# Three inverse root factors moved behind the matmuls, and rows and first weights split in the preceding stage, in a hybrid decoder step

### What does this kernel compute?

```python
def rmsnorm(x, g):
    return x * lax.rsqrt(jnp.mean(x * x, -1, keepdims=True) + EPS) * g
def swiglu(h, wg, wu, wd):
    return (jax.nn.silu(h @ wg) * (h @ wu)) @ wd
...
x = x + even_mixer(rmsnorm(x, norm_mix[0]))          # ends in concat(...) @ w_out_even
x = x + swiglu(rmsnorm(x, norm_ffn[0]), wg0, wu0, wd0)
x = x + odd_mixer(rmsnorm(x, norm_mix[1]))           # begins with h @ w_in_odd: u, z, xbc, dt
x = x + swiglu(rmsnorm(x, norm_ffn[1]), wg1, wu1, wd1)
```

### What was edited?

The rows that enter the three projections carry the gain but not the inverse root; that factor is multiplied in behind the matmuls. In a feed-forward stage it is applied to G's banks before the SiLU and once more to the SiLU's result, which is then multiplied with U's banks. In the odd projection VectorE applies it as it takes each third out of PSUM, where ScalarE copied before. Rounding, low parts, squares and their sums of seven of the eight blocks, and the split of the first weights, stand in the stage ahead. The factor is made by three matmuls with ones, a square root over 128 x 1056 and a reciprocal over 128 x 1056. The last D weights go into the rooms of G and U. The diff is cut to its core.

```diff
+            f = ffn_rooms(g, 0, even)
+            f.norm = deferred_norm(g, 2, "n1")
+            stage_project_out(g, f, ins["w_out_even"][0], "oe", reload=True)
+            f.next = deferred_norm(g, 1, "n2")
+            f.next_weight = ins["w_in_odd"][0][:, ODD_XBC:ODD_XBC + P]
...
+        low_in = g.hl
         block = st.enter_context(nc.Block())
...
                              weight[:, m * P:(m + 1) * P].rearrange("(k p) n -> p k n", p=P)
...
+                if m in (2, 3):
+                    kind = "GU"[m - 2]
...
                 if m >= 2:
                     pe.wait_ge(added, m - 1)
+                if m == KD - 1:
+                    for k in range(KD):
+                        last = one(m, wh, low_in, k, k == 0, False)
+                    last.then_inc(low_read, 1)
...
-                    cols = slice(k * P, (k + 1) * P)
-                    last = split_passes(g, pe, 4 * (m % 2), wh[:, m % 2, cols], wl[:, m % 2, cols], g.hh[:, k, :],
-                                        g.hl[:, k, :], k == 0, k == KD - 1)
+                    one(m, wh, high_in, k, k == 0 and m < KD - 1, False)
+                    if m < KD - 1:
+                        one(m, wh, low_in, k, False, False)
...
             for m in range(1, KD):
                 high(m)
+                if m in (3, 4):
+                    kind = "GU"[m - 3]
...
                     act.wait_ge(added, m - 1)
-                    square(act, m - 2)
-            for m in range(KD - 2, KD):
-                act.wait_ge(added, m + 1)
-                square(act, m)
+                    norm.high(act, m - 2)
...
                 if k == 0:
                     low(0)
             low(1)
             for m in range(KD):
...
@@ -1872,22 +1907,38 @@
                     low(m + 2)
                 xv = g.xt[:, m, :].rearrange("p (c n) -> p c n", c=3)
                 dve.tensor_tensor(xv, g.ps[:, 4 * (m % 2):4 * (m % 2) + 3, 0:THIRD], xv, ALU.add).then_inc(added, 1)
...
-                    add_square(dve, m - 1)
-            add_square(dve, KD - 1)
...
+def deferred_norm(g, which, tag):
...
+    def high(act, k):
+        act.activation(g.hh[:, k, :], g.xt[:, k, :], ACT.Copy, scale=gain[:, k:k + 1]).then_inc(n.rounded, 1)
+    def low(dve, k):
+        dve.wait_ge(n.rounded, k + 1)
+        dve.scalar_tensor_tensor(out=g.hl[:, k, :], in0=g.xt[:, k, :], scalar=gain[:, k:k + 1],
+                                 in1=g.hh[:, k, :].bitcast(F32), op0=ALU.mult, op1=ALU.subtract).then_inc(n.lowered, 1)
...
+    def sums(pe, total):
+        pe.wait_ge(summed, KD)
+        for b, (lo, hi) in enumerate(((0, 512), (512, 1024), (1024, T))):
+            last = pe.matmul(g.ps[:, 5 + b, 0:hi - lo], g.c("ones"), total[:, lo:hi], start=True, stop=True)
         last.then_inc(spread_out, 1)
...
+    def root(act, to, eps):
+        replicated = bass.AP(g.ps[:, 5, 0:1].tensor, g.ps[:, 5, 0:1].offset, [list(g.ps[:, 5, 0:1].ap[0]), [1, T]])
+        act.wait_ge(n.eps_set, 1)
+        act.wait_ge(spread_out, 1)
+        act.activation(to, replicated, ACT.Sqrt, scale=1.0 / D, bias=eps).then_inc(rooted, 1)
+    def invert(dve, to, root_of):
+        dve.wait_ge(rooted, 1)
+        dve.reciprocal(to, root_of).then_inc(n.inverted, 1)
...
+                kind = "GU"[half]
+                sp.wait_ge(split[kind], 2 * CHUNKS)
+                src = source["D"][(CHUNKS - 1) * 2 * P:CHUNKS * 2 * P, half * 512:(half + 1) * 512]
+                sp.dma_start(raw[kind].rearrange("p (k n) -> p k n", k=2), src.rearrange("(k p) n -> p k n", p=P)
+                             ).then_inc(raw_in[kind], 16)
...
+            def hidden_first():
+                pe.wait_ge(split["G"], 1)
+                for k in range(KD):
+                    pe.wait_ge(norm.rounded, k + 1)
+                    one("G", wh, g.hh, k, k == 0, False)
+                    one("G", wl, g.hh, k, False, False)
+                norm.sums(pe, total)
+                for k in range(KD):
+                    pe.wait_ge(norm.lowered, k + 1)
+                    last = one("G", wh, g.hl, k, False, k == KD - 1)
+                last.then_inc(made["G"], 1)
...
+                room = "GU"[half] if tail else "D"
+                pe.wait_ge(split[room], 2 * CHUNKS + 1 if tail else 2 * c - 1 + half)
...
-                        pe.wait_ge((silu, joined)[m], 2 * c + half + 1)
+                        pe.wait_ge((lifted, joined)[m], 2 * c + half + 1)
...
+                        if at(c, 0) and half == 0 and n == 0:
...
+                        if at(c, 0) and half == 0:
+                            pe.wait_ge(norm.rooted, 1)
...
+                        elif at(c, 0) or at(c, 1):
+                            pe.wait_ge((lifted, joined)[n], 2 * c + half)
...
             def activate(f, first=False):
-                act.wait_ge(made["G"], f + 1)
+                act.wait_ge(lifted, f + 1)
                 if not first:
                     act.wait_ge(joined, f)
-                act.activation(thirds(gate), g.ps[:, 0:3, 0:THIRD], ACT.Silu).then_inc(silu, 1)
+                act.activation(gate, lift_to, ACT.Silu).then_inc(silu, 1)
...
+            norm.high(act, KD - 1)
+            norm.square(act, KD - 1, squares)
+            norm.root(act, root, eps[:, :])
...
+            if following:
+                high("D", 2 * CHUNKS - 2)
+                act.wait_ge(scaled, 2 * CHUNKS)
+                act.wait_ge(hid_low, 2 * CHUNKS)
+                for k in range(KD - 1):
+                    act.wait_ge(added, 8 * CHUNKS - 7 + k)
+                    following.high(act, k)
+                    if k < KD - 2:
+                        following.square(act, k, squares)
...
+            def lift(f, first=False):
+                dve.wait_ge(made["G"], f + 1)
+                if first:
+                    dve.wait_ge(norm.inverted, 1)
+                else:
+                    dve.wait_ge(silu, f)
+                dve.tensor_tensor(thirds(lift_to), g.ps[:, 0:3, 0:THIRD], thirds(inverse), ALU.mult).then_inc(lifted, 1)
+            def scale(f):
+                dve.wait_ge(silu, f + 1)
+                dve.tensor_tensor(gate, gate, inverse, ALU.mult).then_inc(scaled, 1)
             def join(f, first=False):
-                dve.wait_ge(silu, f + 1)
+                dve.wait_ge(scaled, f + 1)
...
                     low("D", 2 * c - 2)
+                lift(2 * c, first=at(c, 0))
                 low("G", 2 * c + 1)
+                scale(2 * c)
                 join(2 * c, first=at(c, 0))
                 low("U", 2 * c + 1)
                 hid(par, 0, 2 * c)
                 if not at(c, 0):
                     add(c, 0)
                     low("D", 2 * c - 1)
-                if not final:
-                    low("G", 2 * c + 2)
+                lift(2 * c + 1)
+                low("G", 2 * c + 2)
+                scale(2 * c + 1)
                 join(2 * c + 1)
                 if not final:
                     low("U", 2 * c + 2)
                 hid(par, 1, 2 * c + 1)
...
+            norm.low(dve, 5)
+            norm.low(dve, 6)
+            norm.add(dve, KD - 2, squares, total)
+            norm.low(dve, 7)
+            norm.add(dve, KD - 1, squares, total)
+            norm.invert(dve, inverse, root)
...
+            low("D", 2 * CHUNKS - 2)
+            add_one(CHUNKS, 0, 0)
+            add_one(CHUNKS, 0, 1)
+            dve.wait_ge(made["U"], 2 * CHUNKS)
+            following.low(dve, 0)
+            add_one(CHUNKS, 0, 2)
+            following.low(dve, 1)
+            add_one(CHUNKS, 0, 3)
+            following.low(dve, 2)
+            following.add(dve, 0, squares, total)
+            add_one(CHUNKS, 1, 0)
+            following.low(dve, 3)
+            add_one(CHUNKS, 1, 1)
+            following.add(dve, 1, squares, total)
+            add_one(CHUNKS, 1, 2)
+            following.low(dve, 4)
+            following.add(dve, 2, squares, total)
+            add_one(CHUNKS, 1, 3)
+            following.low(dve, 5)
...
                     for k in range(KD):
-                        wait_normed(pe, k)
+                        pe.wait_ge(norm.rounded, k + 1)
+                        for lhs in (wh_first, wl_first):
+                            for c in range(3):
+                                one(lhs, g.hh, k, c, k == 0 and lhs is wh_first, False)
+                    for k in range(KD):
+                        pe.wait_ge(norm.lowered, k + 1)
                         for c in range(3):
-                            last = third(m, c, k)
+                            last = one(wh_first, g.hl, k, c, False, k == KD - 1)
                             if k == KD - 1:
                                 last.then_inc(made, 1)
+                    norm.sums(pe, total)
                     return
+                pe.wait_ge(w_split, m)
...
-                    if n == 3:
-                        pe.wait_ge(hist_placed, 12)
...
+                if m == 1:
+                    turn_history()
```

(253 more changed lines are left out.)

229 lines of the change are left out of this document (117 added, 112 removed).

### What does the profiler show before the change?

One profiled execution on the slowest core, in us unless ns is written; L12 is line 12 of the kernel. 1 busy time (PEld: TensorE's weight loads), 2 busy tenths in 40 slices (PEclk: granted clock), 3 DMA queues, 4 the chain that ended last, 5 costly groups with the idle time before them and its releaser, 6 DMA issues. The chain is left out here.

```text
span 3062.1 us, 39350 instructions
## 1 busy us (share of the span) xinstructions
PE 2862.9 (93%) x16611; PEld 2634.2 (86%) x16611; DVE 1382.6 (45%) x1886; ACT 729.5 (24%) x1397; POOL 387.2 (13%) x352
## 2 busy tenths in 40 slices
PE   6989999898798999999999799887889999999998
PEld 5967787675498999999999699754889999999997
DVE  5589887882224332333233553375342332323334
ACT  4433233543112111111111233212221111111110
POOL 2267134122201000000000100060010000000000
PEclk8999999999899999999999799966989999999999
DMA  5023453042411211111110311111111112111111
GB/s 176 15 90 116 122 164 104 17 143 72 146 32 49 61 43 42 42 42 51 53 42 28 97 31 44 33 71 31 56 48 43 42 42 63 42 42 42 42 49 64
DMA packets 226340, 193.86 MB, mean 63 GB/s; under 512 B 23067, under 2 KB 185135, under 8 KB 226025
## 3 DMA queue, kind: packets, MB, share of 16 engines
q1 hardware_dynamic: 218577, 168.94, 18.5%
q0 software_dynamic: 7584, 22.30, 2.3%
HBM read 155.33 MB, written 35.73 MB: 62 GB/s over the span
## 5 line engine op out<-in xcount | busy, mean ns | idle before, releaser
L2210 DVE TENSOR_TENSOR xt<-ps,xt 128x1056 f32<-128x1056 f32 x176 | 221.1, 1256 | 204.0 <-PE ps L1994 204.0
L1994 PE MATMUL ps<-ffn_high,f_whG 128*128 128x352 f32 x1056 | 230.1, 326 | 13.0 <-DVE ffn_low L1921 8.6
L1994 PE MATMUL ps<-f_hidh,f_whD 128*128 128x352 f32 x1056 | 228.5, 324 | 9.9 <-DVE f_wlD L2189 9.9
L1994 PE MATMUL ps<-ffn_low,f_whG 128*128 128x352 f32 x1056 | 229.6, 326 | 0.0
L1994 PE MATMUL ps<-ffn_low,f_whU 128*128 128x352 f32 x1056 | 228.7, 324 | 0.0
L1994 PE MATMUL ps<-f_hidh,f_wlD 128*128 128x352 f32 x1056 | 228.7, 324 | 0.0
L1994 PE MATMUL ps<-f_hidl,f_whD 128*128 128x352 f32 x1056 | 228.1, 324 | 0.0
L1994 PE MATMUL ps<-ffn_high,f_whU 128*128 128x352 f32 x1056 | 227.8, 323 | 0.0
L1994 PE MATMUL ps<-ffn_high,f_wlG 128*128 128x352 f32 x1056 | 227.5, 324 | 0.0
L1994 PE MATMUL ps<-ffn_high,f_wlU 128*128 128x352 f32 x1056 | 226.6, 323 | 0.0
L1116 PE MATMUL ps<-pe_wh,even_high 128*128 128x512 f32 (+1 forms) x504 | 204.8, 406 | 12.6 <-POOL pe_wl L817 12.5
(11 more groups left out here) (507 smaller groups left out, 4894.8 us busy)
## 6 DMA issues: line engine op xcount, KB each, us to landing
pe_raw<-in_w_in_even_dram SPq DMA_DIRECT2D x56, 256.0 KB, 3.4
ht_even<-in_w_gate_dram SPq DMA_DIRECT2D x22, 512.0 KB, 5.1
ht_even<-in_w_up_dram SPq DMA_DIRECT2D x22, 512.0 KB, 6.4
ht_even<-in_w_down_dram SPq DMA_DIRECT2D x22, 512.0 KB, 3.9
ht_odd<-in_w_gate_dram SPq DMA_DIRECT2D x22, 512.0 KB, 5.1
ht_odd<-in_w_up_dram SPq DMA_DIRECT2D x22, 512.0 KB, 5.9
ht_odd<-in_w_down_dram SPq DMA_DIRECT2D x22, 512.0 KB, 3.9
xt_spill<-xt SPq DMA_DIRECT2D x16, 528.0 KB, 6.5
```

Of the source, the lines that this page charges most:

```text
L1994: last = pe.matmul(g.ps[0:out_rows, b0 + c, 0:THIRD], lhs, rhs[:, c * THIRD:(c + 1) * THIRD], start=(first and n == 0), stop=(final and n ...
L2210: dve.tensor_tensor(xv, g.ps[:, 3 * (m % 2):3 * (m % 2) + 3, 0:THIRD], xv, ALU.add).then_inc(added, 1)
```

### What were the times without the change?

| what | value |
|---|---|
| time, median of 3 runs | 3063.32 us (3061.34 to 3069.65) |
| time of the profiled execution | 3063.89 us |
| its span | 3062.1 us |
| TensorE matmuls busy | 2862.9 us, 93% |
| VectorE busy | 1382.6 us, 45% |
| ScalarE busy | 729.5 us, 24% |
| GpSimd busy | 387.2 us, 13% |
| mean granted TensorE clock | 0.955 |

### What was expected?

TensorE was taken to bound the kernel where the change acts. Savings of 31.2 + 13.1 + 11 us made 55.3 us, of which 54 were kept, giving 3009 us, range 2994 to 3032.

### Did it help?

Change in run time: -1.1%.

The changed kernel takes 3030.6 us (median of four runs, 3029.68 to 3036.98), beside 3065.82 us for the kernel before, here with a fourth run. The ratio is 0.989, with a 95% interval of 0.9869 to 0.9911: about 35 us less between the medians. The profiled execution has a span of 3027.9 us, against 3062.1 us, which is 34.2 us less.

A forecast was written before the change was run, and what follows sets the result against it.

The forecast's parts named there:

- The norm ahead of each feed-forward stage: Seam between projection and first gate block: 20.3 us shrink to some 4.7, saving 15.6 us, twice.
- The last down weights: Ends of both feed-forward stages: early loading and splitting removes four waits, 9.9 us, and restarts, saving 13.1 us.
- The start of the odd projection: Up to the second block's start: 43.6 us become 32.7, including a new wait for split weights, saving 11 us.
- I keep 54 of it, as the fuller VectorE order in the odd projection should cost a little: Whole kernel: 54 of the summed 55.3 us are kept, allowing for fuller VectorE work in the odd projection.
- The way to slower: Ahead of bank releases: added VectorE operations cost TensorE 1.5 us in each of 61 blocks, 92 us; slower chance 0.03.

### Why was the prediction right in direction and too large in size?

The forecast was 3009 us, 54 us under the kernel before; the kernel came to 3030.6 us, about 35 us under. (The 54 us were counted from a median of 3063.32 us over three runs; with a fourth run it is 3065.82 us.) The direction held and the time lay just inside the upper end of the range of 2994 to 3032. Faster had been given a chance of 0.95; the gain is clear of the noise but small, 1.1% of the time, and the forecast's own 54 us were 1.8%. The main cause of the gain is that the two feed-forward stages start with rows already scaled by the gain, rounded, split and squared: each seam shrank by 16.4 us, and with these rows made late again (the factor still behind the matmuls) the kernel took 3064.9 us, no faster than before. That time also holds what the last down weights gained and the odd projection lost; the seams themselves lost 29.2 of their 32.8 us. The main cause of the missing 19 us is a new wait in the odd projection: with one block of ScalarE's order put right there, the kernel took 3012.7 us.

- **The norm ahead of each feed-forward stage** was to save 15.6 us. It saved 16.42 and 16.35 us. The remaining seam was put at 4.7 us and measured 3.9. Inside, two terms were off against each other: no restart at the lower clock came behind the 1.76 us gap, where 1.6 us had been set, and the ones-matmuls took 1.85 us where 1.1 had been set.
- **The last down weights** were to save 13.1 us over both stages. The loops with their ends became 9.55 us shorter. The waits did go, from 9.9 us to 0.6. The forecast added 1.6 us of restart at the lower clock for each stage. The kernel before paid that in the first stage only: there it started six triples (three matmuls of 352 columns each) in 4.54 us behind the wait, while behind the second stage's last wait, from 3031.54 to the last triple at 3042.76, 23 steps took 11.22 us, which is the full clock. With that 1.6 us and the 0.6 us of new waits, 2.2 of the 3.6 us that fell short are found; the other 1.4 us stay open.
- **The start of the odd projection** was to save 11 us, counting restart and history transposes. The mechanism was right: the second block waits for weights that are split behind the wide reciprocal. That wait was put at 9.6 us and was 10.6: the square root was set at 1.4 us, and it took 2.4, as a table load of 1.28 us on ScalarE stands ahead of its 1.14. The reciprocal was put at 7 us and takes 6.75, which is luck: it was a choice between 1.3 us and 17 us "in proportion", and the plain proportion, 0.215 us for 9 columns, gives 25 us for 1056. To the start of the second block the stretch is 13.65 us shorter. That leaves out the history transposes and the slow restart, about 2 us each, which the forecast had counted here and which fell into the next stretch; counted its way, some 9.6 us were saved.
- **The step that failed** is "I keep 54 of it, as the fuller VectorE order in the odd projection should cost a little". It allowed 1.3 us. The blocks of the odd projection became 22.6 us longer (about 18.6 without the 4 us just named), and VectorE was the wrong engine. The change moved TensorE's transposes of the tail one block later, but left ScalarE's copy of that tail ahead of its copy of the turned columns. So TensorE, behind its block, turned a tail, ScalarE copied it, ran the SiLU, and only then emptied the two banks that TensorE needed next. Six waits made 14.2 us. The granted clock over 100 us of this stretch was 0.95, against 1.00 without the waits, which is some 5 us more. With the copy of the turned columns put first, the only difference, the stretch was 2.4 us longer than before instead of 22.6, so these waits and what followed from them had cost 20.2 us, and the kernel took 3012.7 us. That this is only 3.7 us from the forecast is in part luck, as misses cancel: the two norms gave 1.6 us more than forecast, the down weights 3.6 and the start of the odd projection 1.4 us less, and its blocks, without the 4 us just named, became 1.6 us shorter where 1.3 us longer had been allowed. The Trainium skill, in "PSUM — Partial Sum Buffer", section "Engine vs sequencer instructions", calls the queues of ScalarE, VectorE and GpSimd strict first-in, first-out. This trace agrees: ScalarE was idle for 10.25 us with a copy ready to run behind one whose wait was not yet met.
- **The way to slower**, VectorE's additional operations in front of the bank releases, did not come. TensorE waited 0.6 us in all for additions in the down work of both feed-forward stages, although VectorE's busy time rose from 1382.6 to 1511.7 us. The two wide multiplications for each block of hidden columns are hidden.

How the wait could have been foreseen: for the blocks of the odd projection the forecast looked at VectorE alone. It did not write down, for one block, the order of ScalarE's waits beside the order of TensorE's issues. The diff changed the block number of TensorE's `turn_tail` from m - 1 to m - 2 and of its `turn_xs` from m - 2 to m - 3, while ScalarE's `store_tail(m - 2)`, the copy of the tail, kept its place ahead of `place_xs`, the copy of the turned columns. That one line closes the loop from TensorE to ScalarE and back.

### What carries over to other kernels?

A factor that is constant along the contracted dimension can be multiplied in behind a matmul; the gain comes when this frees the work on the operands to move into the stage ahead, as here, where 29.2 of 32.8 us hung on that. When a producer's step is moved by one iteration, look at every consumer that waits for it, and put what is already ready to run ahead of that wait: the place of one such copy in ScalarE's order was worth 17.9 us. Moving the consumer by one iteration too was not tried. A long operation off the critical path is best issued behind short ones that the critical engine needs next; splitting the second block's weights ahead of the reciprocal gave 7.3 us. The two repairs were each tried alone, not together.

### What did the runs show of the hardware?

The reciprocal on VectorE takes 6.75 us on 128 x 1056 f32, 6.4 ns a column, where an addition of the same shape takes 1.26 us, 1.2 ns a column: 5.4 times as long. Nine columns had taken 0.215 us, so a plain proportion from there (25 us) would have missed the wide one by far. The Trainium skill, in "VectorE: DVE Perf Modes", section "Walkthrough: the 8-slice pipeline in each mode", describes the reciprocal as an iterative divide with a repeat count of 8. The trace cannot show how the divide is done; what it shows is the factor of 5.4 in time.

Gaps of the same length had different consequences for TensorE's clock. Behind 1.76 us of waiting for a barrier the triples started 0.48 us apart almost at once; behind 3.49 us the next ones came 0.88 us apart, the lower level. Of two waits of 2.48 us at the ends of the feed-forward stages before, one was followed by triples 0.88 us apart and the other was not:

```profile
1710.04 1.08 PE L1994 MATMUL ps<-f_hidh,f_wlD 128*128 128x352 f32 x3
1710.92 1.08 PE L1994 MATMUL ps<-f_hidh,f_whD 128*128 128x352 f32 x3
...
3031.54 0.74 PE L1994 MATMUL ps<-f_hidh,f_whD 128*128 128x352 f32 x3 [2.48 <-DVE f_wlD L2189]
3032.12 0.65 PE L1994 MATMUL ps<-f_hidl,f_whD 128*128 128x352 f32 x3
3032.60 0.64 PE L1994 MATMUL ps<-f_hidh,f_wlD 128*128 128x352 f32 x3
```

A run of waits of about 2.4 us, one for each block, was first without effect on the granted clock, and then it fell to 0.88 over 14 us (changed kernel; columns: window, length, busy of TensorE, of its weight loads, VectorE, ScalarE, GpSimd, then granted clock, DMA share, GB/s):

```profile
1795.00:1809.00 14.00, 12.63 (x81) 12.36 (x81) 7.99 (x13) 2.14 (x5) 0.00 (x0) 1.00 0.05 4
1809.00:1823.00 14.00, 11.93 (x68) 11.96 (x69) 7.07 (x13) 2.08 (x4) 0.00 (x0) 0.88 0.15 37
```
